# One-hot rows of four tokens by three VectorE instructions over 512 elements in place of eight over 128

## The chip, the cores and the metric

The kernel runs on all 8 cores of one Trainium2 chip, each core on its own sample of the batch; the cores exchange nothing. The metric is the device time of the slowest core in microseconds (us). A difference of about 2% is what a measurement of this kernel can tell from no change.

## The reference

The kernel computes one layer: retention and differential attention, an output projection, and then an expert retrieval (PEER) over 16,384 experts. The change touches the last part alone:

```python
def block_fn(hb):
    t = hb.shape[0]
    q = (hb @ w_query).reshape(t, PEER_HEADS, 2, PEER_HALF)
    s = jnp.einsum('thpc,hpnc->thpn', q, sub_keys).astype(jnp.float32)
    v1, i1 = lax.top_k(s[:, :, 0], PEER_TOPK)
    v2, i2 = lax.top_k(s[:, :, 1], PEER_TOPK)
    ...
    gate = jax.nn.softmax(best, axis=-1).astype(hb.dtype)
    u = expert_u[experts]
    vsel = expert_v[experts]
    act = jax.nn.gelu(jnp.einsum('thkd,td->thk', u, hb), approximate=False)
    return jnp.einsum('thk,thkd->td', gate * act, vsel)
```

An expert's number is 128 times a first index (0 to 127) plus a second index (0 to 127). Each token has 8 heads with 16 chosen experts, so 128 pairs of indices, each with one gate.

## The kernel before

The kernel does not gather experts. It multiplies every expert by every token and weights the results with a matrix G that holds the gates, zero for experts that a token did not choose. The 2,048 tokens of a core go in 8 blocks (NBLK) of 256 tokens, and the 16,384 experts in 64 pairs of 128-expert rows (NPAIR), so the main loop has 8 times 64 steps, called pairs here.

**G of four tokens (a group).** For each token the 128 chosen pairs lie along the partitions. `iT` holds, for each token, the first index, the second index and the gate, one value per partition. From these VectorE builds two one-hot matrices of 128 by 128 in bf16: `OA` has a one in the column of the first index, `OB` has the gate in the column of the second index (`dve_group`, lines 1500 to 1513). TensorE multiplies the two, four tokens at a time, into a PSUM bank (`pe_group`, line 778), and ScalarE copies the bank into `G` (`act_group`, line 1109). `OA`, `OB` and the PSUM bank have two buffers each. Semaphore `O_AB` says that a group's one-hot matrices are written, `O_mm` that its matmuls are done, `O_G` that G is written. VectorE may start group n only when the matmuls of group n - 2 are done.

**Where the groups lie.** A block has 64 groups (NGRP). The 64 groups of block 0 are built by themselves, before the main loop (`dve_X`, first loop). The groups of block b + 1 are built inside the main loop of block b, in its pairs 38 to 62: `groups_at` gives two groups to 11 of these pairs and three to 14 of them (pairs 39, 41, 43, 45, 46, 48, 50, 52, 54, 55, 57, 59, 61, 62). In pairs 0 to 37 VectorE does the routing of the next block instead (`dve_route`, the top-16 searches). The last block builds no groups. So there are 7 blocks with groups inside.

**The order of a pair.** Each engine has its order written out. TensorE: the 16 matmuls of the hidden activations (line 798), the 8 of the output of two pairs before (line 810), then the groups that VectorE was given in the previous pair. ScalarE: the gelu (line 1125), then the previous pair's groups. VectorE: the product of gelu and G (line 1573, `W`), then this pair's groups. SyncE loads the expert tables three pairs ahead. GpSimd does nothing in the main loop but one small residual addition for each block.

Of the kernel before, what the change touches and what calls it, by code (L numbers as in the profile page):

```python
# [14 lines left out]
ALU = mybir.AluOpType  # L15
# [18 lines left out]
NGRP = 64  # L34
# [227 lines left out]
def route_steps_at(p):  # L262

    n = 2 * RSTEPS
    return min(n, (p + 1) * n // R_PAIRS) - min(n, p * n // R_PAIRS)


def groups_at(p):

    first, last = R_PAIRS, NPAIR - 1  # L270
    upto = lambda q: 0 if q < first else min(NGRP, (q - first + 1) * NGRP // (last - first))
    return range(upto(p - 1) if p else 0, upto(p))
# [870 lines left out]
def dve_program(v, k):  # L1143
# [56 lines left out]
    fence(v, k, 4)  # L1200
    dve_Q(v, k, own)
    dve_X(v, k, own)


# [292 lines left out]
    yield  # L1497


def dve_group(v, k, n):  # L1500

    q = n % NGRP
    if n % NGRP == 0:
        v.wait_ge(k.s("R_iT"), 2 * (n // NGRP) + 2)
    if n >= 2:
        v.wait_ge(k.s("O_mm"), n - 1)
    iT = k.iT[q // 32]
    for j in range(4):
        t = (4 * q + j) % 128
        v.tensor_scalar(out=k.OA[n % 2][:, j, :], in0=k.iotaB, scalar1=iT[:, 0, t:t + 1], scalar2=None, op0=ALU.is_equal)  # L1510
        ins = v.tensor_scalar(out=k.OB[n % 2][:, j, :], in0=k.iotaB, scalar1=iT[:, 1, t:t + 1], scalar2=iT[:, 2, t:t + 1],  # L1511
                              op0=ALU.is_equal, op1=ALU.mult)
    ins.then_inc(k.s("O_AB"), 1)


def both_tiles(v, k, own, b):
    yield from dve_route(v, k, own, 2 * b)
    yield from dve_route(v, k, own, 2 * b + 1)
# [32 lines left out]
def dve_sum(v, k, b):  # L1551

    v.wait_ge(k.s("X_out"), NPAIR * (b + 1))
    for q in range(4):
        n = 4 * b + q
        if n >= 2:
            v.wait_ge(k.s("X_res"), n - 1)
        v.tensor_tensor(out=k.ot[n % 2], in0=k.pbank(q), in1=k.gate2[:, (q % 2) * 512:(q % 2) * 512 + 512], op=ALU.mult).then_inc(k.s("X_sum"), 1)  # L1558


def dve_X(v, k, own):
    for n in range(NGRP):
        dve_group(v, k, n)
    steps = iter(())
    for i in range(NSTEP):
        b, p = i // NPAIR, i % NPAIR
        if p == 0:
            v.wait_ge(k.s("O_G"), NGRP * (b + 1))
            steps = both_tiles(v, k, own, b + 1) if b + 1 < NBLK else iter(())
        v.wait_ge(k.s("X_gel"), i + 1)  # L1570
        if i >= NR:
            v.wait_ge(k.s("X_out"), i - NR + 1)
        v.tensor_tensor(out=k.W[i % NR].rearrange("p a t -> p (a t)"), in0=k.gel[i % NR].rearrange("p a t -> p (a t)"),  # L1573
                        in1=k.G[b % 2][:, 2 * p:2 * p + 2, :].rearrange("p a t -> p (a t)"), op=ALU.mult).then_inc(k.s("X_W"), 1)
        if b >= 1 and p == 1:
            dve_sum(v, k, b - 1)
        for _ in range(route_steps_at(p)):
            next(steps, None)
        if b + 1 < NBLK:
            for g in groups_at(p):  # L1580
                dve_group(v, k, NGRP * (b + 1) + g)
    dve_sum(v, k, NBLK - 1)


# [191 lines left out]
```

## Time and profile before

| | us |
|---|---|
| median of 3 runs | 4350.96 |
| lowest and highest run | 4350.95, 4406.26 |
| the profiled execution | 4365.33 |
| its span on the slowest core | 4363.8 |
| spans of the eight cores | 4333.0 to 4363.8 |
| granted TensorE clock of the cores, mean | 0.869 to 0.875 |

In the rows below, a timeline row begins with the start in us from the start of the span and the duration in us; then come engine, source line, operation, output<-input with shapes, and count. A bracket at the end is how long the engine had been idle and what released it. In rows that group instructions by line, the numbers behind the bar are the total busy us, the mean ns of one, and the idle time before them with its releaser. PE is TensorE, PEld its weight loads, DVE VectorE, ACT ScalarE, POOL GpSimd. PEclk 1.00 is a granted clock of 2.4 GHz, 0.50 is 1.2 GHz.

### The profile page before, as it was taken

The page shows a single profiled execution, that of the slowest core. Times are in us where ns is not written, and L with a number is a line of the kernel's source. Part 1 is how long each engine was busy: PE and PEld are TensorE (multiplying, and loading weights), DVE is VectorE, ACT ScalarE, POOL GpSimd, SP SyncE. Part 2 cuts the span into 40 slices and gives each one's busy share as a digit, 9 for nine tenths or more (in the row PEclk, how much of TensorE's full clock was granted, in tenths as well). Part 3 has the DMA queues.
Part 4 walks back from the last instruction along what each step waited for, and adds up shares of the span by engine and source line. Part 5 has one row for each costly group of instructions (what it writes and reads, how often), then busy time and mean ns, then how long its engine had stood idle before and what let it go on. Part 6 is the DMA issues. An engine that isn't in the chain of part 4 may idle for free.

```text
span 4363.8 us, 65096 instructions; the slowest of 8 cores (4333.0 to 4363.8 us)
## 1 busy us (share of the span) xinstructions
PE 3124.0 (72%) x19067; PEld 1883.9 (43%) x19368; DVE 2638.7 (60%) x8982; ACT 1290.2 (30%) x2039; POOL 294.5 (7%) x250
## 2 busy tenths in 40 slices
PE   6555355888802773487888887878878878788899
PEld 1122222222201553254655655655655655555666
DVE  0244533677701355977777878768778778778611
ACT  0133422777600332221321312312312312312311
POOL 0132222110100110000000000000000000000000
PEclk8777577999955886588999999999999999989999
DMA  8923733744397333056676676676676676676698
GB/s 216 185 64 65 102 61 46 121 57 60 41 111 113 113 129 116 1 198 217 206 249 218 206 244 221 208 252 216 202 252 218 208 250 218 213 245 213 207 310 280
DMA packets 200472, 747.74 MB, mean 171 GB/s; under 512 B 21433, under 2 KB 23737, under 8 KB 193725
## 3 DMA queue, kind: packets, MB, share of 16 engines
q1 hardware_dynamic: 188370, 657.57, 45.7%
q0 software_dynamic: 6864, 80.22, 14.9%
q10 hardware_dynamic: 4896, 5.77, 0.4%
q8 instruction: 168, 2.75, 0.3%
q14 instruction: 174, 1.43, 0.1%
HBM read 781.18 MB, written 109.63 MB: 204 GB/s over the span
## 4 chain that ended last, share of the span: by engine, by line
PE 43%; DVE 27%; issue 11%; DMA 6%; ACT 5%; POOLq 5%; POOL 2%; SPq 1%; DVEq 1%; ACTq 0%
PE psum L798 12%; PE psum L810 11%; POOLq L228 4%; PE psum L778 4%; DVE arena L1511 3%; DVE arena L1510 3%; PE psum L610 2%; DMA arena<-sd 2%; PE psum L728 2%; ACT arena L1021 2%; DVE arena L1484 2%; PE psum L653 2%; PE psum L666 1%; DVE arena L1436 1%; PE psum L466 1%
## 5 line engine op out<-in xcount | busy, mean ns | idle before, releaser
L810 PE MATMUL psum<-arena 128*128 128x512 bf16 x3858 | 969.2, 390 | 210.7 <-DVE arena L1573 131.1
L798 PE MATMUL psum<-arena 128*128 128x256 bf16 x8192 | 1007.4, 277 | 9.8 <-DMA arena<-tabu 9.0
L798 PEld LDWEIGHTS psum<-arena 128*128 128x128 bf16 x8192 | 822.5, 101 | 187.0 <-issue 24.9
L1125 ACT ACTIVATE arena<-psum 128x512 bf16<-128x512 f32 x512 | 305.7, 597 | 1316.4 <-PE psum L798 1301.8
L810 PEld LDWEIGHTS psum<-arena 128*128 128x128 bf16 x4096 | 402.8, 100 | 608.5 <-issue 251.4
L1510 DVE TENSOR_SCALAR arena<-arena 128x128 bf16<-128x128 bf16 x2048 | 519.6, 254 | 208.9 <-PE psum L778 199.9
L1511 DVE TENSOR_SCALAR arena<-arena 128x128 bf16<-128x128 bf16 x2048 | 641.9, 313 | 0.1
L778 PE MATMUL psum<-arena 128*128 128x128 bf16 x2048 | 311.5, 332 | 213.4 <-DVE arena L1511 211.2
L1109 ACT ACTIVATE arena<-psum 128x512 bf16<-128x512 f32 x512 | 287.8, 596 | 494.5 <-PE psum L778 494.2
L1573 DVE TENSOR_TENSOR arena<-arena 128x512 bf16<-128x512 bf16 x512 | 215.0, 420 | 244.5 <-ACT arena L1125 235.4
L778 PEld LDWEIGHTS psum<-arena 128*128 128x128 bf16 x2048 | 220.3, 132 | 310.7 <-issue 271.1
L1021 ACT ACTIVATE arena<-psum 128x1024 bf16<-128x1024 f32 x288 | 287.5, 1025 | 107.2 <-PE psum L653 92.2
L1394 DVE TENSOR_TENSOR arena<-arena 128x512 f32<-128x512 f32 x256 | 186.5, 728 | 99.5 <-ACT arena L1021 90.1
L1645 POOL TENSOR_TENSOR arena<-arena 128x512 f32<-128x512 f32 x32 | 39.6, 1272 | 2679.6 <-DVE arena L1558 2679.6
L703 PE MATMUL psum<-arena 128*128 128x512 bf16 x249 | 62.2, 413 | 187.1 <-POOLq L228 185.6
L666 PE MATMUL psum<-arena 128*128 128x512 bf16 x269 | 109.0, 405 | 35.9 <-DVE arena L1406 35.9
L1434 DVE MAX8 arena<-arena 128x8 f32<-128x128 f32 x256 | 71.7, 280 | 101.6 <-DMA arena<-sd 101.5
L728 PE MATMUL psum<-arena 128*128 128x256 bf16 x1024 | 116.0, 275 | 18.7 <-ACT arena L1078 17.2
L610 PE MATMUL psum<-arena 128*128 128x512 bf16 x405 | 113.5, 442 | 17.2 <-DMA arena<-hTd 16.1
L653 PE MATMUL psum<-arena 64*128 64x512 bf16 x576 | 116.4, 401 | 11.5 <-ACT arena L1021 10.1
L466 PE MATMUL psum<-arena 128*2 128x512 f32 x192 | 93.7, 645 | 42.9 <-DMA arena<-w_mod 30.3
L703 PEld LDWEIGHTS psum<-arena 128*128 128x128 bf16 x256 | 27.3, 108 | 221.8 <-issue 198.3
(218 smaller groups left out, 3190.0 us busy)
## 6 DMA issues: line engine op xcount, KB each, us to landing
arena<-tabu SPq DMA_DIRECT2D x512, 512.0 KB, 4.8
arena<-tabv SPq DMA_DIRECT2D x512, 512.0 KB, 4.9
tabu<-put POOLq DMA_DIRECT2D x16, 2048.0 KB, 24.3
tabv<-pvt POOLq DMA_DIRECT2D x16, 2048.0 KB, 42.4
arena<-w_mod SPq DMA_DIRECT2D x12, 2048.0 KB, 16.1
arena<-x SPq DMA_DIRECT2D x32, 512.0 KB, 4.0
sd<-arena SPq DMA_DIRECT2D x16, 1024.0 KB, 5.4
arena<-sd SPq DMA_DIRECT2D x16, 1024.0 KB, 6.5
```

Of the source, the lines that this page charges most:

```text
L610: ins = pe.matmul(k.pbank(bank), lhsT=k.hTe[tt // 3 % 2][:, tt % 3, dc, :], rhs=k.wbE[:, dc, lo:lo + 512], start=dc == 0, stop=dc == 7)
L653: ins = pe.matmul(k.pbank(2 * (i % 2) + half), lhsT=k.kT_diff[rows, h, kt * 128:(kt + 1) * 128], rhs=k.qT_diff[rows, h, g * 512:(g + 1) * ...
L728: ins = pe.matmul(pq[:, j, :], lhsT=k.wqb[:, dc, hp * 128:(hp + 1) * 128], rhs=k.h2T[b % 2][:, dc, :], start=dc == 0, stop=dc == 7)
L778: ins = pe.matmul(pg[:, :, j], lhsT=k.OB[n % 2][:, j, :], rhs=k.OA[n % 2][:, j, :], start=True, stop=True)
L798: ins = pe.matmul(pa[:, j, :], lhsT=k.U[i % NR][:, j, dc, :], rhs=k.h2X[b % 2][:, dc, :], start=dc == 0, stop=dc == 7)
L810: ins = pe.matmul(k.pbank(2 * t + half), lhsT=k.W[i % NR][:, j, t * 128:(t + 1) * 128], rhs=k.V[i % NR][:, j, half * 512:(half + 1) * 512] ...
L1021: act.activation(out=k.ET[i % NET], in_=k.psum[:, 2 * (i % 2):2 * (i % 2) + 2, :].rearrange("p b n -> p (b n)").bitcast(F32), func=AF.Exp, ...
L1109: act.activation(out=k.G[b % 2][:, :, 4 * q:4 * q + 4], in_=k.pbank(6 + n % 2).rearrange("p (a t) -> p a t", t=4), func=AF.Copy).then_inc( ...
L1125: act.activation(out=k.gel[i % NR].rearrange("p a t -> p (a t)"), in_=k.pbank(4 + i % 2), func=AF.Gelu).then_inc(k.s("X_gel"), 1)
L1510: v.tensor_scalar(out=k.OA[n % 2][:, j, :], in0=k.iotaB, scalar1=iT[:, 0, t:t + 1], scalar2=None, op0=ALU.is_equal)
L1511: ins = v.tensor_scalar(out=k.OB[n % 2][:, j, :], in0=k.iotaB, scalar1=iT[:, 1, t:t + 1], scalar2=iT[:, 2, t:t + 1], op0=ALU.is_equal, op1 ...
L1573: v.tensor_tensor(out=k.W[i % NR].rearrange("p a t -> p (a t)"), in0=k.gel[i % NR].rearrange("p a t -> p (a t)"), in1=k.G[b % 2][:, 2 * p: ...
```

## The change

In `dve_group` the loop over four tokens, with two `tensor_scalar` instructions of 128 elements each, is replaced by three `tensor_tensor` instructions over 4 by 128 elements. The first writes the comparison with the second index into `OB`, the second writes `OA`, the third multiplies `OB` by the gates in place. Their first input is the row 0 to 127 (`iotaB`) repeated for each of the four tokens; their second input is one value of `iT` for each token, repeated 128 times. All operands are bf16. The third instruction waits for a semaphore that the first one raises. What is computed is the same.

```diff
-def dve_group(v, k, n):
+def dve_group(v, k, own, n):
...
-    iT = k.iT[q // 32]
-    for j in range(4):
-        t = (4 * q + j) % 128
-        v.tensor_scalar(out=k.OA[n % 2][:, j, :], in0=k.iotaB, scalar1=iT[:, 0, t:t + 1], scalar2=None, op0=ALU.is_equal)
-        ins = v.tensor_scalar(out=k.OB[n % 2][:, j, :], in0=k.iotaB, scalar1=iT[:, 1, t:t + 1], scalar2=iT[:, 2, t:t + 1],
-                              op0=ALU.is_equal, op1=ALU.mult)
-    ins.then_inc(k.s("O_AB"), 1)
+    t = (4 * q) % 128
+    row = lambda which: k.iT[q // 32][:, which, t:t + 4].unsqueeze(2).to_broadcast([128, 4, 128])
+    io = k.iotaB.unsqueeze(1).to_broadcast([128, 4, 128])
+    v.tensor_tensor(out=k.OB[n % 2], in0=io, in1=row(1), op=ALU.is_equal).then_inc(own.sem, own.up())
+    v.tensor_tensor(out=k.OA[n % 2], in0=io, in1=row(0), op=ALU.is_equal)
+    v.wait_ge(own.sem, own.n)
+    v.tensor_tensor(out=k.OB[n % 2], in0=k.OB[n % 2], in1=row(2), op=ALU.mult).then_inc(k.s("O_AB"), 1)
```

The two calls in `dve_X` pass `own`, VectorE's semaphore for its own order.

## Rows read from the trace of the kernel before

**Rows 1.** The page: span, busy shares, and the chain's engines and lines.

```profile
span 4363.8 us, 65096 instructions; the slowest of 8 cores (4333.0 to 4363.8 us)
PE 3124.0 (72%) x19067; PEld 1883.9 (43%) x19368; DVE 2638.7 (60%) x8982; ACT 1290.2 (30%) x2039; POOL 294.5 (7%) x250
...
PE 43%; DVE 27%; issue 11%; DMA 6%; ACT 5%; POOLq 5%; POOL 2%; SPq 1%; DVEq 1%; ACTq 0%
```

**Rows 2.** Busy time by stretch: start:end, length, then each engine, PEclk, DMA.

```profile
1781.00:1884.00 103.00, 66.66 (x266) 37.61 (x267) 99.05 (x512) 38.72 (x65) 0.00 (x0) 0.50 0.00 1
1887.00:2073.00 186.00, 150.87 (x963) 98.06 (x980) 145.38 (x509) 33.83 (x54) 0.00 (x0) 0.92 0.71 243
2073.00:2207.00 134.00, 113.09 (x818) 82.43 (x829) 99.98 (x485) 47.67 (x84) 0.00 (x0) 1.00 0.63 202
4159.00:4364.00 205.00, 194.18 (x1313) 130.18 (x1335) 26.07 (x59) 32.84 (x55) 4.93 (x4) 0.99 0.86 296
```

**Rows 3.** Waits from 1781 to 1884 us: total us, times, longest.

```profile
PE psum L778 <- DVE arena L1511: 34.3, 61, 2.6
PE psum L778 <- ACT arena L1109: 2.2, 3, 0.8
```

**Rows 4.** Waits from 1884 us to the end, the whole main loop.

```profile
DVE arena L1510 <- PE psum L778: 199.9, 168, 3.7
PE psum L778 <- DVE arena L1511: 176.9, 112, 2.9
```

**Rows 5.** Timeline within block 0's groups: two groups' starts, TensorE and ScalarE.

```profile
1784.68 0.25 DVE L1510 TENSOR_SCALAR arena<-arena 128x128 bf16<-128x128 bf16 x1
1784.84 0.31 DVE L1511 TENSOR_SCALAR arena<-arena 128x128 bf16<-128x128 bf16 x1
...
1785.02 1.01 PE L778 MATMUL psum<-arena 128*128 128x128 bf16 x4 [0.53 <-DVE arena L1511]
...
1786.13 0.60 ACT L1109 ACTIVATE arena<-psum 128x512 bf16<-128x512 f32 x1 [0.95 <-PE psum L778]
1786.22 0.25 DVE L1510 TENSOR_SCALAR arena<-arena 128x128 bf16<-128x128 bf16 x1
```

**Rows 6.** Timeline within the main loop: a third group, and the next pair.

```profile
2100.69 1.04 PE L778 MATMUL psum<-arena 128*128 128x128 bf16 x8
...
2101.40 0.25 DVE L1510 TENSOR_SCALAR arena<-arena 128x128 bf16<-128x128 bf16 x1 [1.17 <-PE psum L778]
...
2102.72 0.31 DVE L1511 TENSOR_SCALAR arena<-arena 128x128 bf16<-128x128 bf16 x1
2102.94 0.42 DVE L1573 TENSOR_TENSOR arena<-arena 128x512 bf16<-128x512 bf16 x1
...
2103.28 0.25 DVE L1510 TENSOR_SCALAR arena<-arena 128x128 bf16<-128x128 bf16 x1
2103.28 0.60 PE L778 MATMUL psum<-arena 128*128 128x128 bf16 x4 [1.56 <-DVE arena L1511]
...
2103.67 1.95 PE L798 MATMUL psum<-arena 128*128 128x256 bf16 x16
...
2106.14 0.31 DVE L1511 TENSOR_SCALAR arena<-arena 128x128 bf16<-128x128 bf16 x1
...
2107.19 1.04 PE L778 MATMUL psum<-arena 128*128 128x128 bf16 x8
```

**Rows 7.** VectorE's tensor_tensor groups by line and shape.

```profile
L1573 DVE TENSOR_TENSOR arena<-arena 128x512 bf16<-128x512 bf16 x512 | 215.0, 420 | 244.5 <-ACT arena L1125 235.4 <-issue 2.1
L1394 DVE TENSOR_TENSOR arena<-arena 128x512 f32<-128x512 f32 x256 | 186.5, 728 | 99.5 <-ACT arena L1021 90.1 <-DVE arena L1394 0.5
L1481 DVE TENSOR_TENSOR arena<-arena 128x2048 f32<-128x2048 f32 x32 | 73.4, 2293 | 3.8 <-DVE arena L1471 0.6
...
L1249 DVE TENSOR_TENSOR arena<-arena 128x512 bf16<-128x512 f32 x32 | 49.1, 1574 | 5.1 <-POOL arena L1662 5.1
...
L1418 DVE TENSOR_TENSOR arena<-arena 128x512 f32<-128x512 f32 x16 | 11.1, 693 | 2.8 <-DVE arena L1415 2.8
```

**Rows 8.** VectorE's timeline: two 512-element products in a row, no wait between.

```profile
2213.35 1.28 DVE L1558 TENSOR_TENSOR arena<-psum,arena 128x512 f32<-128x512 f32 x2
```

**Rows 9.** Timeline where routing ends: TensorE after an idle time.

```profile
2060.84 1.01 PE L778 MATMUL psum<-arena 128*128 128x128 bf16 x4 [2.81 <-DVE arena L1511]
...
2063.10 3.47 PE L798 MATMUL psum<-arena 128*128 128x256 bf16 x16
```

More of the change, by code:

```diff
@@ L1562, in dve_X @@
     for n in range(NGRP):
-        dve_group(v, k, n)
+        dve_group(v, k, own, n)
     steps = iter(())
@@ L1580, in dve_X @@
             for g in groups_at(p):
-                dve_group(v, k, NGRP * (b + 1) + g)
+                dve_group(v, k, own, NGRP * (b + 1) + g)
     dve_sum(v, k, NBLK - 1)
```

## The prediction

> **What bounds the kernel now.** I read the page first. TensorE is busy for 72% of the span and VectorE for 60%; the chain that ended last lies 43% on TensorE and 27% on VectorE [rows 1]. Neither is the limit everywhere, so the change has to be read by stretch. The changed function runs in two kinds of stretch, which the view by stretch shows [rows 2]. From 1781 to 1884 us block 0's 64 groups are built alone: VectorE is busy for 99 of 103 us, TensorE has the clock 0.50 and is not the limit. From 2073 to 2207 us a block's main loop runs with the groups of the next block in it: here VectorE is busy for 100 of 134 us and TensorE for 113. From 1887 to 2073 us VectorE routes, and no group is built; the last row is the last block, with neither.
>
> The waits say what one group costs in each. In the first stretch TensorE waits 61 times for VectorE's last one-hot instruction (line 1511) and hardly for anything else [rows 3]. Two starts of a group are 1786.22 - 1784.68 = 1.54 us apart, with eight instructions back to back, and TensorE is idle for 0.53 us before each group [rows 5]. So this stretch is 64 groups by 1.54 = 99 us long, and VectorE's spacing sets it.
>
> In the main loop TensorE waits 112 times for line 1511, 176.9 us in all, and VectorE waits 168 times for TensorE's group matmuls [rows 4]. 112 is 7 blocks by 16. 14 of these 16 are the pairs with three groups. The timeline shows why [rows 6]: TensorE does two groups (8 matmuls at 2100.69). VectorE may start the third only when the first of these is done, at 2101.40. It ends at 2102.72 + 0.31 = 2103.03, and TensorE, idle for 1.56 us, starts the third at 2103.28. In these pairs the duration of a group, from its first start to its last end (1.63 us), lies wholly on the path: with it a pair goes on, without it the pair would be shorter. The pairs with two groups have no such wait. The other 2 of the 16 are the first groups after routing, one with 2.81 us of idle TensorE [rows 9]; VectorE comes late to them, so their length is on the path as well.
>
> **The change, step by step.** Removed for each group: four instructions of line 1510 and four of line 1511. They last 0.25 and 0.31 us but overlap. Line 1511 starts 0.16 us after line 1510 [rows 5], and four such couples take 1.54 us.
>
> Added: three tensor_tensor instructions of 512 elements. No row shows one of all-bf16 operands whose second input repeats one value. The bounds are these [rows 7]. Below: line 1573, all bf16 and 512 elements, each operand read straight through, 420 ns. Above: line 1394, 728 ns, in f32. Line 1249 shows 1574 ns, but beside GpSimd at work, which is idle in both stretches (0.00 of POOL in the first three rows of [rows 2]), so I leave it out. Between them lies line 1418, f32, 693 ns. Which is nearest? Line 1481 is the same operation (is_equal) with the same way of reading: a row repeated as the first input, one value repeated along the innermost direction as the second. It takes 2293 ns for 2048 elements, 1.12 ns for each, and with line 1418 it fits (2293 - 693) / 1536 = 1.04 ns per element and 160 ns once. Line 1573 is at half of that per element, (420 - 160) / 512 = 0.51. So the question is whether bf16 operands keep the double rate when one input repeats a value. I take the single rate, because line 1481 shares the access and the double rate of line 1573 is seen only for inputs that are read straight through. That gives 0.69 us for one instruction.
>
> The Trainium skill states it more sharply. "Vector Engine (DVE) Microarchitecture Reference", section 5.1 "Performance modes", tells that on trn2 a two-source operation on 2-byte operands ran at the single rate with one element read 16 times as an input. No row here shows it; by that page the sum is the one made here.
>
> Without a wait between them, instructions overlap by 0.09 us. Two of 0.69 us take 1.28 us together [rows 8], so the second starts 0.59 us after the first; and line 1573 lasts 0.42 us with the next start 0.34 us after it [rows 6]. I take 0.60 us of spacing. One group is then 3 x 0.60 = 1.80 us from start to start (before 1.54), and 0.60 + 0.60 + 0.69 = 1.89 us from first start to last end (before 1.63). Both grow by 0.26 us.
>
> The added wait: the third instruction waits for the first. The first ends 0.69 us after its start, and the third is due only at 1.20, since the second lies between them. So the wait costs nothing, and nothing behind it is held. Without that second instruction it would cost some 0.1 us per group.
>
> One rule weighs against this from the other side. The trace shows eight short instructions in 1.54 us and prices three long ones at 1.80. In the Trainium skill, "VectorE: DVE Perf Modes", "Rules for kernel authors", the advice is to keep the number of instructions down, since each pays a flush. By that advice the group would become shorter; here the short ones overlap so well that the fixed part saved is less than what the slower rate adds.
>
> The first stretch: 64 x 0.26 = 16.6 us longer, all on the path, since VectorE has no idle time there.
>
> The main loop: 112 waits x 0.26 = 29.1 us longer. The other groups have to stay hidden. In a pair after a three-group pair, count from the third group's start (2101.40). Before, two more groups end at 2106.14 + 0.31 - 2101.40 = 5.05 us, and TensorE wants them from 5.79 us on. After, VectorE's third group takes until 1.80, line 1573 until 2.13, the two groups end at 2.13 + 1.80 + 1.89 = 5.82. TensorE starts the third group at 1.88 + 0.26 = 2.14 and wants the next two from 2.14 + 3.91 = 6.05 us on. They stay 0.2 us ahead of it, and the second of them is wanted later still. Over a pair, VectorE's work is 3 x 1.80 + 0.34 = 5.74 us against a distance of 2107.19 - 2100.69 = 6.50 us plus 0.26. So no new wait. The cover ends when a group's spacing passes about 2.0 us; then two-group pairs wait too.
>
> Nothing else moves: the DMAs, their queues, GpSimd and ScalarE's order are the same, and the expert loads get a little more time. ScalarE's copy of a group takes 0.60 us of each 1.54 [rows 5], so it isn't the limit either way.
>
> **Sum.** 16.6 + 29.1 = 46 us. The profiled execution, 4365.3 us with 4363.8 of span, would become 4411. It stood 14 us over the median, and I put the same 46 us on the median of 4350.96: **4397 us**, 1.1% longer.
>
> **The rivals.**
>
> A. The double rate holds. Then an instruction lasts 0.42 us and the next starts 0.34 later: 1.10 us from first start to last end, 0.53 less than before, and the 112 waits give back 59 us. In the first stretch VectorE could do a group in 1.02 us, but with two buffers a group starts only after the matmuls of the one before the last: 1.10 + 1.01 + some 0.2 of handovers, halved, is 1.16 us, 0.38 less, times 64 = 24 us. In sum -83: 4268 us, 1.9% faster. For it: the types are those of line 1573. Against it: the repeated input. The table of rates in the Trainium skill's "VectorE: DVE Perf Modes" ("The perf-mode tier table") gives bf16 tensor_tensor in SBUF the double rate, without regard to repeated inputs; by it this would be the forecast.
>
> B. TensorE's clock falls in the group stretches. It is granted 1.00 there and 0.92 in the routing stretch [rows 2]; after the 2.81 us of idle time the next 16 matmuls took 3.47 us instead of 1.95 [rows 9, 6]. If the idle time of 1.56 + 0.26 = 1.82 us were enough to bring that on, each of the 98 three-group pairs would lose 1.52 us more: +149, 4546 us, 4.5% slower. It decides from an idle time somewhere between 1.56 us, which keeps 1.00, and 2.81 us. Against it: 1.82 lies close to the harmless end.
>
> C. Single rate, but instructions cost what line 1394 shows: 728 ns, spacing 0.64. A group takes 1.92 and 2.01 us, 0.38 more, times 176 = +67: 4418 us. Spacing remains under 2.0, so no new waits.
>
> D. The groups' extra length is absorbed in the main loop, by waits that follow and shrink, and only the first stretch pays: +17, 4368 us. Against it: behind the third group TensorE goes straight to the hidden matmuls, with no other wait in the pair [rows 6].
>
> **How the numbers follow.** Forecast (single rate, 4385 to 4410) 0.70, C 0.08, D 0.07, A 0.10, B 0.03, and 0.02 for what I did not see. The range takes in the forecast, C and D: 4366 to 4424. A lies about on the border of 2% (4264 us), half of its chance beyond it. Two per cent is about what a measurement of this kernel can tell from no change. Faster by over 2%: 0.05; slower by over 2% (above 4438): 0.04; within: 0.91.
>
> **What would show it.** In the changed profile, lines 1508 to 1513 must have 512 of each of three tensor_tensor groups at about 0.69 us; at 0.42 it is A, at 0.73 C. The starts of two groups in the first stretch must be 1.80 us apart, and that stretch about 116 us long. TensorE's idle time before the third group must read 1.82 us, still 16 times in a block; more than 16 would mean that the cover of the other groups is gone. The clock there must read 1.00; if less, B. The forecast is wrong if VectorE's rate for a repeated bf16 value is not the single one, or if these waits are not the ones on the path.

## The result and the profile after

The changed kernel is 1.1% slower: the ratio of its runs to those of the kernel before is 1.0106, with a 95% interval of 1.006 to 1.0152. Within 2%, as forecast, and slower by the 46 us in 4351 that the prediction worked out (1.0106). The plain medians over ten runs each (4509.56 against 4375.09 us) mix in executions in which some cores were granted a lower TensorE clock, with either kernel and more often with this one, so all ratios here are taken from the executions without it; there the changed kernel took 4400.6 to 4409.3 us. The profiled execution took 4405.02 us, with 4403.2 of span on core 0.

The page of the changed kernel, against [rows 1]: about as much TensorE, and more VectorE with fewer instructions.

```profile
span 4403.2 us, 63349 instructions; the slowest of 8 cores (4384.0 to 4403.2 us)
PE 3149.3 (72%) x19368; PEld 1885.2 (43%) x19368; DVE 2765.8 (63%) x6422; ACT 1289.9 (29%) x2039; POOL 294.2 (7%) x250
```

VectorE's instructions by line and shape (total us, mean ns | idle before), against [rows 7]:

```profile
L1510 DVE TENSOR_TENSOR arena<-arena 128x512 bf16<-128x512 bf16 x512 | 351.7, 687 | 133.8 <-PE psum L778 124.9 <-ACT arena L1101 9.0
L1511 DVE TENSOR_TENSOR arena<-arena 128x512 bf16<-128x512 bf16 x512 | 350.2, 684 | 0.0
L1513 DVE TENSOR_TENSOR arena<-arena 128x512 bf16<-128x512 bf16 x512 | 350.2, 684 | 0.0
L1573 DVE TENSOR_TENSOR arena<-arena 128x512 bf16<-128x512 bf16 x512 | 214.2, 418 | 242.3 <-ACT arena L1125 239.7 <-issue 1.8
```

Four groups have the same types and the same number of elements. The three new ones take 684 to 687 ns, the old product 418. The only difference in the rows is the line.

The timeline within block 0's groups, against [rows 5]:

```profile
1779.41 0.68 DVE L1510 TENSOR_TENSOR arena<-arena 128x512 bf16<-128x512 bf16 x1
...
1780.01 0.68 DVE L1511 TENSOR_TENSOR arena<-arena 128x512 bf16<-128x512 bf16 x1
1780.61 0.68 DVE L1513 TENSOR_TENSOR arena<-arena 128x512 bf16<-128x512 bf16 x1
1780.85 0.60 ACT L1109 ACTIVATE arena<-psum 128x512 bf16<-128x512 f32 x1 [1.21 <-PE psum L778]
1781.21 0.68 DVE L1510 TENSOR_TENSOR arena<-arena 128x512 bf16<-128x512 bf16 x1
...
1781.59 1.01 PE L778 MATMUL psum<-arena 128*128 128x128 bf16 x4 [0.83 <-ACT arena L1109]
```

Starts are 0.60 us apart, and a group is 1781.21 - 1779.41 = 1.80 us. The bracket in the last row names ScalarE, whose copy ended at 1781.45. That copy is of the group just before (it follows that group's matmuls), while TensorE needs the copy of two groups before; what TensorE waited for is VectorE's product, done at 1781.29. The label goes by what ended last, not by what was needed.

The timeline in the main loop, a three-group pair, against [rows 6]:

```profile
2107.93 1.04 PE L778 MATMUL psum<-arena 128*128 128x128 bf16 x8
...
2108.64 0.69 DVE L1510 TENSOR_TENSOR arena<-arena 128x512 bf16<-128x512 bf16 x1 [0.65 <-PE psum L778]
...
2109.85 0.69 DVE L1513 TENSOR_TENSOR arena<-arena 128x512 bf16<-128x512 bf16 x1
...
2110.78 0.60 PE L778 MATMUL psum<-arena 128*128 128x128 bf16 x4 [1.82 <-DVE arena L1513]
2111.17 1.95 PE L798 MATMUL psum<-arena 128*128 128x256 bf16 x16
```

A group lasts 2109.85 + 0.69 - 2108.64 = 1.90 us, and TensorE's idle time has grown from 1.56 to 1.82. The clock in this stretch still reads 1.00 (it stands behind POOL's 0.00), against [rows 2]:

```profile
2080.00:2210.00 130.00, 106.36 (x779) 77.48 (x777) 113.85 (x196) 46.30 (x82) 0.00 (x0) 1.00 0.62 197
```

To add up, the same core has to be compared, since the kernel before was profiled with core 4 as its slowest. These rows give, for a line, the shortest, median and longest duration in ns and the first and last start in us, on core 0: first the kernel before, then the changed one.

```profile
L778 PE MATMUL psum<-arena x2048: 268/314/503, 1766.8 to 4103.4; 128*128 128x128 bf16 x187
L798 PE MATMUL psum<-arena x8192: 268/273/503, 1865.0 to 4329.9; 128*128 128x256 bf16 x200
L810 PE MATMUL psum<-arena x4096: 375/379/635, 1872.1 to 4335.0; 128*128 128x512 bf16 x196
```

```profile
L778 PE MATMUL psum<-arena x2048: 269/314/502, 1772.5 to 4160.8; 128*128 128x128 bf16 x187
L798 PE MATMUL psum<-arena x8192: 269/273/502, 1887.0 to 4389.4; 128*128 128x256 bf16 x200
L810 PE MATMUL psum<-arena x4096: 376/379/634, 1894.8 to 4394.4; 128*128 128x512 bf16 x196
```

The first stretch (first start of 778 to first of 798) went from 98.2 to 114.5 us, 16.3 longer. The main loop (from there to the last start of 810) went from 2470.0 to 2507.4, 37.4 longer. Of that, the 112 waits for the one-hot work account for 28.7 us (on core 0, 176.7 before, 202.2 + 3.2 after, as four of them now bear ScalarE's label); the rest is not in the changed function. It differs from core to core: the same subtraction gives 40.0 us on core 2, 33.3 on core 4, 25.4 on core 6 and 32.8 as the mean of the eight, while the growth of the waits is 28.5 to 28.9 us on each.

### The profile page after: what moved, and what is told of

It reads as the page before. It is cut to its first block, busy times and chain, and to the rows that moved or that the text cites. A ratio compares the mean times of both kernels' runs of the same rounds, so it can differ in the third digit from the quotient of the medians.

```text
span 4403.2 us, 63349 instructions; the slowest of 8 cores (4384.0 to 4403.2 us)
## 1 busy us (share of the span) xinstructions
PE 3149.3 (72%) x19368; PEld 1885.2 (43%) x19368; DVE 2765.8 (63%) x6422; ACT 1289.9 (29%) x2039; POOL 294.2 (7%) x250
## 4 chain that ended last, share of the span: by engine, by line
PE 45%; DVE 25%; issue 11%; DMA 6%; ACT 5%; POOLq 4%; POOL 2%; SPq 1%; DVEq 1%; ACTq 0%
PE psum L798 12%; PE psum L810 12%; PE psum L778 5%; POOLq L228 4%; PE psum L610 2%; DVE arena L1510 2%; DMA arena<-sd 2%; PE psum L728 2%; DVE arena L1513 2%; ACT arena L1021 2%; DVE arena L1484 2%; PE psum L653 2%; PE psum L666 2%; PE psum L703 1%; PE psum L466 1%
## 5 line engine op out<-in xcount | busy, mean ns | idle before, releaser
L810 PE MATMUL psum<-arena 128*128 128x512 bf16 x4096 | 1002.2, 389 | 197.2 <-DVE arena L1573 128.7
L798 PEld LDWEIGHTS psum<-arena 128*128 128x128 bf16 x8192 | 825.2, 101 | 191.5 <-issue 28.1
L810 PEld LDWEIGHTS psum<-arena 128*128 128x128 bf16 x4096 | 401.7, 99 | 607.8 <-issue 248.0
L1510 DVE TENSOR_TENSOR arena<-arena 128x512 bf16<-128x512 bf16 x512 | 351.7, 687 | 133.8 <-PE psum L778 124.9
L778 PEld LDWEIGHTS psum<-arena 128*128 128x128 bf16 x2048 | 220.3, 132 | 355.9 <-issue 316.2
L1573 DVE TENSOR_TENSOR arena<-arena 128x512 bf16<-128x512 bf16 x512 | 214.2, 418 | 242.3 <-ACT arena L1125 239.7
L1511 DVE TENSOR_TENSOR arena<-arena 128x512 bf16<-128x512 bf16 x512 | 350.2, 684 | 0.0
L1513 DVE TENSOR_TENSOR arena<-arena 128x512 bf16<-128x512 bf16 x512 | 350.2, 684 | 0.0
L703 PE MATMUL psum<-arena 128*128 128x512 bf16 x256 | 65.2, 419 | 185.7 <-POOLq L228 185.7
L666 PE MATMUL psum<-arena 128*128 128x512 bf16 x288 | 116.6, 405 | 35.9 <-DVE arena L1406 35.9
L610 PE MATMUL psum<-arena 128*128 128x512 bf16 x416 | 115.3, 443 | 11.5 <-DMA arena<-hTd 11.5
## 6 DMA issues: line engine op xcount, KB each, us to landing
arena<-w_mod SPq DMA_DIRECT2D x12, 2048.0 KB, 16.3
```

What stands on the lines that cost most here:

```text
L666: pe.matmul(k.pbank(4), lhsT=v, rhs=et[:, 0:512], start=kt == 0, stop=kt == NK - 1)
L778: ins = pe.matmul(pg[:, :, j], lhsT=k.OB[n % 2][:, j, :], rhs=k.OA[n % 2][:, j, :], start=True, stop=True)
L798: ins = pe.matmul(pa[:, j, :], lhsT=k.U[i % NR][:, j, dc, :], rhs=k.h2X[b % 2][:, dc, :], start=dc == 0, stop=dc == 7)
L810: ins = pe.matmul(k.pbank(2 * t + half), lhsT=k.W[i % NR][:, j, t * 128:(t + 1) * 128], rhs=k.V[i % NR][:, j, half * 512:(half + 1) * 512] ...
L1510: v.tensor_tensor(out=k.OB[n % 2], in0=io, in1=row(1), op=ALU.is_equal).then_inc(own.sem, own.up())
L1511: v.tensor_tensor(out=k.OA[n % 2], in0=io, in1=row(0), op=ALU.is_equal)
```

## The experiments

### Each half alone

`first_only` uses the new function in the first loop of `dve_X` and the old one (`dve_group_old`, eight instructions) in the main loop; `loop_only` the other way round. The two edits mirror each other; this is the second:

```diff
     for n in range(NGRP):
-        dve_group(v, k, own, n)
+        dve_group_old(v, k, own, n)
```

> The three-instruction form in block 0's 64 groups alone, the eight-instruction form in the main loop. Theory (both stretches pay, each by VectorE's spacing or by the exposed third group): the first stretch is 64 x 0.26 = 17 us longer than before, the main loop as before with 1.56 us of idle TensorE before a third group: 4368 us against 4351. Rival (the loss lies wholly in the main loop, the first stretch hides it): 4351.

> The three-instruction form in the main loop alone, the eight-instruction form in block 0's 64 groups. Theory: first stretch as before (98 us), 112 waits longer by 0.26 us in the main loop, 1.82 us of idle time before a third group: 29 us more than before, 4380. Rival (the main loop absorbs it and only the first stretch pays): 4351. The two halves together should give the whole change's 46 us.

Measured: `first_only` 1.0062 (1.0018 to 1.0105), its fastest run 4371.6 us; `loop_only` 1.0067 (1.0047 to 1.0087), 4385.9 to 4392.0 us in its five fastest. Expected were 4368 and 4380, so 1.004 and 1.007. The first is resolved better by the trace: from the first group's matmuls to the first hidden ones it took 114.5 us with the new function in the first stretch (1765.3 to 1879.8) and 98.4 with the old one (1771.5 to 1869.9), and the other cores agree within 0.1 us. Both halves pay, and each rival falls: the first stretch does not hide the loss, nor does the main loop absorb it.

### Is it the repeated value?

`no_repeat` gives all three instructions a second input that is read straight through, a row of ones; it leaves out the indices and the gates, so its result is not the layer's:

```diff
-    row = lambda which: k.iT[q // 32][:, which, t:t + 4].unsqueeze(2).to_broadcast([128, 4, 128])
+    row = lambda which: k.ones_b.unsqueeze(1).to_broadcast([128, 4, 128])
```

> The second input of the three instructions is a row of 128 ones read straight through and repeated for each of the four tokens, in place of one value repeated 128 times. This leaves out the indices and the gates: each one-hot row has its one in column 1. Theory (the repeated value costs the double rate): each of the three lasts 0.42 us, the next starts 0.34 us later, a group takes 1.10 us from first start to last end, and TensorE's idle time before a third group falls from 1.82 to about 1.03 us: 59 us gained on the 112 waits and 24 in the first stretch against the kernel before, 4268 us. Rival (tensor_tensor of this shape or with is_equal is slow whatever is read, for its count of dimensions or its repeated first input): 0.69 us each and 4397 to 4405 us, as the changed kernel.

Measured: 0.981 (0.9727 to 0.9892), 4266.2 us at best against the 4268 expected. By line and shape, and in the main loop's timeline:

```profile
L1510 DVE TENSOR_TENSOR arena<-arena 128x512 bf16<-128x512 bf16 x512 | 216.4, 423 | 315.9 <-PE psum L778 305.9 <-ACT arena L1101 8.9
...
L1511 DVE TENSOR_TENSOR arena<-arena 128x512 bf16<-128x512 bf16 x512 | 215.2, 420 | 0.0
```

```profile
2060.77 0.60 PE L778 MATMUL psum<-arena 128*128 128x128 bf16 x4 [1.02 <-DVE arena L1513]
```

The same operations, types, shapes and repeated first input now run at 420 ns. So the single rate of the changed kernel comes with the second input. This run changed two things about it, where it lies and how it is read; the next one keeps `iT` and changes the reading alone. Repeating a whole row, as the first input does, costs nothing (420 to 423 ns against 418 to 420 for line 1573).

### The double rate with the right result

`layout` keeps the computation and puts the token innermost, so the second input is four neighbouring values, repeated 128 times as a row:

```diff
-        self.OA = [S.get([4, 128], BF16) for _ in range(2)]; self.OB = [S.get([4, 128], BF16) for _ in range(2)]
+        self.OA = [S.get([128, 4], BF16) for _ in range(2)]; self.OB = [S.get([128, 4], BF16) for _ in range(2)]
-        self.iotaK = S.get([16, 16], F32); self.iotaB = S.get([128], BF16)
+        self.iotaK = S.get([16, 16], F32); self.iotaB = S.get([128, 4], BF16)
-    g.iota(k.iotaB, pattern=[[1, 128]], base=0, channel_multiplier=0, allow_small_or_imprecise_dtypes=True).then_inc(k.s("R_iota"), 1)
+    g.iota(k.iotaB, pattern=[[1, 128], [0, 4]], base=0, channel_multiplier=0, allow_small_or_imprecise_dtypes=True).then_inc(k.s("R_iota"), 1)
-        ins = pe.matmul(pg[:, :, j], lhsT=k.OB[n % 2][:, j, :], rhs=k.OA[n % 2][:, j, :], start=True, stop=True)
+        ins = pe.matmul(pg[:, :, j], lhsT=k.OB[n % 2][:, :, j], rhs=k.OA[n % 2][:, :, j], start=True, stop=True)
-    row = lambda which: k.iT[q // 32][:, which, t:t + 4].unsqueeze(2).to_broadcast([128, 4, 128])
+    row = lambda which: k.iT[q // 32][:, which, t:t + 4].unsqueeze(1).to_broadcast([128, 128, 4])
-    io = k.iotaB.unsqueeze(1).to_broadcast([128, 4, 128])
+    io = k.iotaB
```

> The whole computation, three instructions, but OA and OB are laid out with the token innermost (128 columns by 4 tokens) and the row 0 to 127 is stored with each number four times, so that the second input is four neighbouring values repeated 128 times and no input repeats one value. TensorE then reads both one-hot matrices with a step of 4 elements. Theory (rate is set by the repeated innermost value): 0.42 us for each instruction, a group of 1.10 us, 4268 us as worked out in the prediction's rival A, if TensorE's group matmuls last as long as before (4 in 0.60 us at clock 1.00). Rival (strided reads slow TensorE's loads or matmuls): group matmuls longer, 448 groups in the main loop by whatever one grows; at twice the time (0.4 us more for each group) this is 180 us more and slower than before. Second rival: runs of four elements are too short for the double rate, 0.69 us each and 4400 us.

Measured: 0.9826 (0.973 to 0.9922), 4293.9 us at best, 26 above the 4268 expected, 57 us faster than the kernel before and 107 faster than the changed one. The timeline of a third group:

```profile
2065.68 0.43 DVE L1510 TENSOR_TENSOR arena<-arena 128x512 bf16<-128x512 bf16 x1 [2.31 <-PE psum L778]
2066.02 0.42 DVE L1511 TENSOR_TENSOR arena<-arena 128x512 bf16<-128x512 bf16 x1
2066.35 0.42 DVE L1513 TENSOR_TENSOR arena<-arena 128x512 bf16<-128x512 bf16 x1
...
2067.02 0.64 PE L778 MATMUL psum<-arena 128*128 128x128 bf16 x4 [0.99 <-DVE arena L1513]
2067.48 1.93 PE L798 MATMUL psum<-arena 128*128 128x256 bf16 x16
```

Rows of only four elements keep the double rate, with `iT` as the input. So it is the one value repeated along the innermost direction that halves the rate. Four group matmuls with a step of four elements take 0.64 us in place of 0.60, and the hidden matmuls start 0.46 us after them in place of 0.39 [rows 6]. Beside `no_repeat`, core 0 is 24.8 us longer (4276.2 against 4251.4). The main loop takes 12.4 of it: 448 groups by 0.04 us are 18, part of which shorter waits for VectorE give back (0.99 us before a third group). The first stretch takes 2.4, and 10 us lie ahead of the first group, in work that the two kernels share.

### Was the wait free?

`wait_bare` swaps the last two instructions, so that the product waits at once for what it needs:

```diff
     v.tensor_tensor(out=k.OB[n % 2], in0=io, in1=row(1), op=ALU.is_equal).then_inc(own.sem, own.up())
-    v.tensor_tensor(out=k.OA[n % 2], in0=io, in1=row(0), op=ALU.is_equal)
     v.wait_ge(own.sem, own.n)
-    v.tensor_tensor(out=k.OB[n % 2], in0=k.OB[n % 2], in1=row(2), op=ALU.mult).then_inc(k.s("O_AB"), 1)
+    v.tensor_tensor(out=k.OB[n % 2], in0=k.OB[n % 2], in1=row(2), op=ALU.mult)
+    v.tensor_tensor(out=k.OA[n % 2], in0=io, in1=row(0), op=ALU.is_equal).then_inc(k.s("O_AB"), 1)
```

> The changed kernel with the last two instructions in the other order: OB's comparison, then at once the product that waits for it, then OA. So the wait is no longer covered by an instruction between. Theory (the wait is free in the changed kernel because OA lies between; bare it adds the drain of 0.69 - 0.60 = 0.09 us and 0.10 us of handover): a group takes 1.99 us from start to start and 2.08 from first start to last end, 0.19 more than in the changed kernel, so 12 us more in the first stretch and 21 on the 112 waits: about 33 us above the changed kernel, 4430 to 4438, and idle time of 2.01 us before a third group. The spacing then stands at the edge of 2.0 us where two-group pairs begin to wait, so waits may be more than 16 in a block. Rival (the wait is as dear or as cheap wherever it stands): the changed kernel's 4400.

Measured: 4500.5 and 4506.9 us, some 100 above the changed kernel where 33 were expected. The wait itself is as priced: the product starts 0.80 us after the comparison in place of 0.60, and the first stretch took 126.8 us on core 1 (1775.0 to 1901.8), 12 more than 114.5. The main loop grew by far more than the 21 expected, and by a mechanism that the expectation did not have. The timeline of TensorE in the main loop (weight loads left out):

```profile
2098.72 1.30 PE L778 MATMUL psum<-arena 128*128 128x128 bf16 x8
2101.77 0.73 PE L778 MATMUL psum<-arena 128*128 128x128 bf16 x4 [1.75 <-DVE arena L1513]
2102.21 3.57 PE L798 MATMUL psum<-arena 128*128 128x256 bf16 x16
...
2126.04 0.60 PE L778 MATMUL psum<-arena 128*128 128x128 bf16 x4 [1.75 <-DVE arena L1513]
2126.43 1.95 PE L798 MATMUL psum<-arena 128*128 128x256 bf16 x16
...
2133.00 0.60 PE L778 MATMUL psum<-arena 128*128 128x128 bf16 x4 [2.01 <-DVE arena L1513]
```

and the busy view of two neighbouring 10 us (TensorE's busy time first, its clock behind POOL's 0.00):

```profile
2090.00:2100.00 10.00, 9.43 (x68) 6.62 (x68) 9.13 (x16) 3.46 (x6) 0.00 (x0) 1.00 0.58 190
2100.00:2110.00 10.00, 8.25 (x54) 6.21 (x54) 7.81 (x14) 2.89 (x6) 0.00 (x0) 0.83 0.41 141
```

Three things stand in these rows. The idle time before a third group is 2.01 us where all else is on time. Eight group matmuls take 1.30 us in place of 1.04: the second of two groups comes 0.26 us late, at the border of 2.0 us that the prediction named, and the idle time behind it is 1.75, so the gaps add up to 2.01 again. And after the idle time the 16 hidden matmuls sometimes take 3.57 us in place of 1.95, at the lower clock. Counting such sets of 16 (over 2.5 us) in the group pairs of the whole main loop gives 46 on core 1 and 48 on core 5, against 8 or 9 on a core of the changed kernel and 8 in the kernel before. Eight of them are the main loop's first set and the first pair after each block's routing, as in [rows 9].

The sum, for core 1 in both kernels: the main loop went from 2501.3 to 2594.8 us, 93.5 longer. The time from one set of matmuls to the next gives the parts. Hidden matmuls take 54.2 us more, output matmuls 12.7, the groups with all idle time before them 23.6 (the late second groups are in this figure; 21 were expected), and TensorE's other waits 3 more in sum. So this is the prediction's rival B, at an idle time only 0.19 us above the changed kernel's.

### Where does the clock begin to fall?

`pad1` and `pad2` lengthen the group by one or two memsets of 8 values between OA and the product:

```diff
     v.tensor_tensor(out=k.OA[n % 2], in0=io, in1=row(0), op=ALU.is_equal)
+    v.memset(k.qss[:, 8 * (n % 2):8 * (n % 2) + 8], 0.0)
+    v.memset(k.qrstd[:, 8 * (n % 2):8 * (n % 2) + 8], 0.0)
     v.wait_ge(own.sem, own.n)
```

> The changed kernel with one more short VectorE instruction in each group, a memset of 8 values that nothing reads, between OA and the product. By the rows of other memsets it takes about 0.07 us. Theory (a group's length is on the path, and TensorE's clock falls in the main loop's group pairs once its idle time before the third group, with the stretch around it, grows from 1.82 us, which is harmless, to 2.01 us, where the kernel with the bare wait had 46 slow hidden steps instead of 8): idle time 1.89 us; without a fall of the clock 5 us in the first stretch and 8 on the waits, 4415. The number of slow hidden steps in group pairs, 7 to 9 on a core so far, says where the border lies; each costs about 1.4 us. Rival (the slow steps came from the two-group pairs' new waits or from VectorE's bare wait, not from the idle time): 7 to 9 here and in the next run.

> As the run before, with two such memsets: idle time 1.96 us before a third group, a group's spacing 1.93 us, still below the 2.0 us at which other groups come late. Theory: 9 us in the first stretch and 16 on the waits, 4426, plus 1.4 us for each slow hidden step over 8; if the clock depends on the idle time, some 20 to 40 of them, 4440 to 4480. Rival: 7 to 9 slow steps, 4426.

Measured: 4425.3 us at best (`pad1`), 4416.4 (`pad2`, ratio 1.0157, 1.0065 to 1.025). Both missed their purpose. `pad2`'s timeline:

```profile
2120.62 0.69 DVE L1511 TENSOR_TENSOR arena<-arena 128x512 bf16<-128x512 bf16 x1
2121.25 0.68 DVE L1515 TENSOR_TENSOR arena<-arena 128x512 bf16<-128x512 bf16 x1
2121.25 0.07 DVE L1512 MEMSET arena<- 128x8 f32 x1
...
2122.18 0.60 PE L778 MATMUL psum<-arena 128*128 128x128 bf16 x4 [1.84 <-DVE arena L1515]
```

Two memsets of 0.07 us each move the next start by 0.03 us together (0.63 in place of 0.60), since a short instruction hides in the end of the one before. The idle time became 1.83 and 1.84 us, and the slow sets stayed at 8 on a core (cores 4 and 5 of `pad2`, whose mean granted clock was 0.858 and 0.856 against 0.862 to 0.867 on the others, had 11 and 10).

The traces of the other kernels narrow the border more than these two runs do, when each wait before a third group is paired with the set of 16 that follows it, on all eight cores:

| idle time before the third group, us | kernel | sets at the lower clock |
|---|---|---|
| up to 1.79 | before | 0 of 776 |
| 1.91 | before | 0 of 8 |
| 1.82 | changed | 0 of 765 |
| 2.17 | changed | 6 of 8 |
| 2.01 and 2.02, second group on time | `wait_bare` | 51 of 206 |
| 1.75, second group 0.26 us late | `wait_bare` | 211 of 474 |

The changed kernel has one wait of 2.17 us on each core, just ahead of pair 43 of block 6. On core 0:

```profile
4035.37 1.04 PE L778 MATMUL psum<-arena 128*128 128x128 bf16 x8
4038.57 0.60 PE L778 MATMUL psum<-arena 128*128 128x128 bf16 x4 [2.17 <-DVE arena L1513]
4038.97 3.54 PE L798 MATMUL psum<-arena 128*128 128x256 bf16 x16
```

That is the ninth slow set of the changed kernel, and no bare wait and no late group stands beside it. So the border lies between 1.91 us, which kept the clock eight times, and 2.01 us, which brought it down in a quarter of the cases. Late second groups are not needed for it, though the clock fell more often where they stood.

### Taking the exposed wait away

Three kernels let TensorE do a pair's first group before the output matmuls (`outer`) in place of behind them, in pairs 40 to 63:

```diff
         if i < NSTEP:
             hidden(i)
+        early = 1 if b + 1 < NBLK and p > R_PAIRS + 1 and len(groups_at(p - 1)) else 0
+        if early:
+            pe_group(pe, k, NGRP * (b + 1) + groups_at(p - 1)[0])
         if i >= 2:
             outer(i - 2)
...
-            for g in groups_at(p - 1) if p else ():
+            for g in groups_at(p - 1)[early:] if p else ():
```

> The kernel before (eight instructions), but in the group pairs 41 to 62 TensorE does the pair's first group between the hidden matmuls and the output matmuls, so VectorE can start the third group 1.7 us earlier. Theory (the wait for the third group is wholly on the path: 12 to 14 per block at 1.56 us): a three-group pair falls from 6.5 to about 4.9 to 5.0 us, and the kernel by 6 to 7 blocks' worth, 130 to 150 us: 4200 to 4220. Rival (the idle time only hides another limit, a transfer or ScalarE's copy, that comes up next): less than 50 us gained.

> The changed kernel with the same earlier first group on TensorE. Theory: the exposed third group goes here as well, but now VectorE's sum decides: 64 x 1.80 + 25 x 0.34 = 124 us in the 25 group pairs of a block, against 117 us of TensorE's work there; so 7 blocks x 7 us are left beside the 17 us of the first stretch, and the kernel is some 60 us slower than the one with eight instructions and the same order: 4264 to 4290. Rival (only the latency of a group counts, and it is hidden now): the difference to that kernel shrinks to the first stretch's 17 us.

> Both: token innermost in the one-hot matrices (double rate, if it comes) and the earlier first group on TensorE. Theory: no wait of TensorE for VectorE is left in the three-group pairs, 14 x 7 x 1.56 = 153 us, and 24 us of the first stretch: 4174 us. Rival (TensorE was waiting only for VectorE's one-hot work, which the faster form alone removes): no more than the faster form alone.

Measured, fastest run and ratio: eight instructions (`early_old`) 4204.5 us, 0.9625 (0.953 to 0.972); three (`early_new`) 4276.6, 0.9784 (0.9688 to 0.9879); three with the token innermost (`early_layout`) 4183.7, 0.963 (0.9492 to 0.9767), against 4174 expected. The timeline of a three-group pair of `early_old`, where the third group's matmuls no longer carry a wait of TensorE:

```profile
2109.77 1.95 PE L798 MATMUL psum<-arena 128*128 128x256 bf16 x16
...
2111.56 0.60 PE L778 MATMUL psum<-arena 128*128 128x128 bf16 x4
...
2111.95 1.93 PE L810 MATMUL psum<-arena 128*128 128x512 bf16 x8
2112.27 0.26 DVE L1513 TENSOR_SCALAR arena<-arena 128x128 bf16<-128x128 bf16 x1 [0.37 <-PE psum L778]
...
2113.72 1.04 PE L778 MATMUL psum<-arena 128*128 128x128 bf16 x8
...
2114.55 1.95 PE L798 MATMUL psum<-arena 128*128 128x256 bf16 x16
```

The pair takes 2114.55 - 2109.77 = 4.78 us, where it took 6.5. On core 0 the main loop fell from 2470.0 to 2322.9 us, 147 less against 153 reckoned for 98 waits of 1.56. So nearly all of the wait was on the path. With the changed form the main loop takes 2377.2 us on core 0, 54 more than `early_old`; 49 were expected from VectorE's sum, and the rival (only the length of a single group counts) asked for none. With the token innermost it is 2321.1 us, the same as `early_old`: with the earlier first group the main loop takes as long with this form as with eight instructions, and 4183.7 us differ from 4204.5 by the first stretch (73 us against 98 on core 0). The ratios' intervals overlap, so which of these two is faster as a whole is shown by the stretches of the trace only.

### Length or idle time?

`early_bare` combines the bare wait with the earlier first group.

> The bare wait (a group of 1.99 us) together with the earlier first group on TensorE, which takes the third group's wait away. Theory (it was the long idle time that brought the clock down): VectorE's sum sets the group pairs, 64 x 1.99 + 25 x 0.34 = 136 us for each block against 124 with the covered wait, so 7 x 12 + 12 = 96 us above that kernel's 4277: 4373, some 130 us below the bare wait without the earlier group; slow hidden steps in group pairs about 8 again. Rival (VectorE's longer groups bring the clock down whatever the order): some 46 slow steps again, about 50 us more, 4420 or above.

Measured: 4370.3 to 4381.3 us in its seven fastest runs, 1.0025 (0.9999 to 1.005), against 4373 expected. Slow sets in group pairs: 8 on each core. A group is as long as in `wait_bare`, but outside the first pair after routing TensorE waits at most 1.24 us for a group in place of 2.01, and the clock holds; so it was TensorE's idle time, not VectorE's length, that brought it down.

## Why the prediction was right, step by step

- **Rate of the new instructions**: 0.69 us taken from the f32 rows by their access, 0.684 to 0.687 measured. `no_repeat` shows that the choice between 693 and 420 ns fell for the right reason. The page "Vector Engine (DVE) Microarchitecture Reference" of the Trainium skill, section 5.1, speaks of one element read 16 times; here the trace agrees for 128 times.
- **Spacing 0.60, group 1.80 and 1.89 us**: measured 1.80 and 1.90.
- **First stretch +16.6**: measured 16.3.
- **112 waits, +29.1**: still 112, measured +28.7 in waits, idle time 1.82 as forecast. The main loop as a whole grew by 25 to 40 us from core to core, 33 in the mean; the part beyond the waits was not forecast, and two profiled executions do not settle what it is.
- **Sum, +46**: the two terms hold, 16.3 + 28.7 = 45 us. That the ratio meets 46 us to the last digit is in part luck, as its interval, 1.006 to 1.0152, is 26 to 66 us wide.
- **The added wait costs nothing**: right. The side remark was too low: bare it costs 0.20 us per group, not 0.1, since the overlap of 0.09 us is lost beside the handover of 0.10.
- **Cover to about 2.0 us**: right, at 1.99 the second groups come late.
- **Fewer instructions**: the rule of "VectorE: DVE Perf Modes", "Rules for kernel authors", in the Trainium skill was rightly outweighed here: eight instructions took 1.54 us and three 1.80. With the double rate (`no_repeat`, `layout`) three instructions do beat eight, so the rule holds once the rates are equal.
- **Rival A**, worked out at 4268 us: the mechanism did not occur in the changed kernel (684 to 687 ns, not 420), but its price was tested by `no_repeat` at 4266. The terms were off in part. The waits shrank by 59.4 us as reckoned (176.7 to 117.3 on core 0), but the main loop by 53.4 (2470.0 to 2416.6). The first stretch shrank by 29.9 us where 24 were reckoned (68.3 us on core 0), with TensorE's granted clock at 0.88 there instead of 0.50. On core 5, where it stayed at 0.50, the stretch took 78.5 us, 20 less than before.
- **Rival B** had 0.03 and an open border from 1.56 to 2.81 us. It did not occur at 1.82 us, but it did on six of eight cores behind the changed kernel's one wait of 2.17 us, and at 2.01 in `wait_bare`. The chance was luckier than it was argued: the changed kernel stood less than 0.2 us from it. Its price was too high: in `wait_bare` some 38 of 98 pairs fell, not all.
- **Rivals C and D** fall: no instruction took 728 ns, and the main loop did not absorb the longer group (`loop_only`).

## What to carry to other kernels

Before merging small instructions into a large one, compare rates per element as well as counts: a value repeated along the innermost direction of a two-input bf16 operation halved the rate, and rows of four neighbours with the repetition outside kept it. Look first at what the wait is made of: moving four matmuls ahead of eight others was worth 147 us, more than any form of the instructions. An idle time that grows by tenths of a microsecond on TensorE is not only its own length, as the clock may follow.

## What the runs showed of the hardware

- Behind the idle times of up to 1.91 us before a third group TensorE's clock held in all 784 cases of the kernel before; behind 2.01 us it fell in 51 of 206 (`wait_bare`), behind 2.17 us in 6 of 8 (the changed kernel). In `wait_bare` it cost more than the idle time itself: 54 us on the hidden matmuls of core 1 against 24 for the longer groups.
- A memset of 8 values lasts 65 ns by its row but moved the next instruction by only 10 to 20 ns.
- TensorE's reads of weights and inputs with a step of four bf16 elements cost 0.04 us in 0.60 for four matmuls.
